# A decoder layer on eight cores: from piece 80 on, every second weight piece is issued by ACT's queue

## The chip, the cores and the metric

The kernel runs on the 8 cores of one Trainium2 chip. Each core has TensorE (PE), VectorE (DVE), ScalarE (ACT), GpSimd (POOL) and SyncE (SP), its own on-chip buffer, and 16 DMA engines that bring data from memory. A transfer is started by an instruction on the queue of SP, of ACT or of POOL. The metric is the device time in microseconds (us) of the slowest core. The cores do not talk to each other: each computes a part of the output.

## The reference, cut to what matters

One layer of a hybrid decoder over 256 positions of width 2048, all in float32:

```
u = rms_norm(h); proj = u @ w_in             # mLSTM heads and attention heads
mix = concat(mlstm(proj), attention(proj))
h = h + mix @ w_out
u2 = rms_norm(h)
h = h + (silu(u2 @ w_gate) * (u2 @ w_up)) @ w_down     # 2048 -> 5632 -> 2048
```

The three weights of the last line hold most of the bytes that a core reads.

## The kernel before

Core c holds 64 positions (c // 2) and half of the output columns (c % 2). The work of a core is cut into 348 chunks, and the weights into 174 pieces of two chunks; a piece is one 1 MB transfer (128 partitions of 8 KB). Pieces 0 to 63 are the input and output projections. From piece 64 on (chunk 128, `FFN0`) comes the feed-forward part: eleven groups, each with 4 gate pieces, 4 up pieces and, from the second group on, 2 down pieces, so ten pieces a group.

A piece lies in one of 23 slots of the on-chip buffer: `raw` (4), `raw_x` (5), `raw_b` (3), `raw_late` (7), `area_a` (2), `area_c` (1), `raw_own` (1). `SLOT[p]` is the slot of piece p, and `BEFORE[p]` the piece that had the slot until then. The plan is worked out ahead, in order of the pieces: each takes the slot that comes free first. From piece 77 on, 22 slots are in rotation and `BEFORE[p]` is p - 22. `piece_landed[slot]` tells that a piece has landed; `chunk_used` is counted up by PE after the last matmul of every chunk.

SP issues all weight pieces in order of p (L505). Ahead of each it waits until PE has used both chunks of `BEFORE[p]` (`wait_slot`). The last piece, 173, is issued in two halves (L500, L501). PE (`own_chunk`, matmul at L793) waits for a piece at its first chunk and multiplies its four tiles; a piece shows as eight matmul records. ACT's part in the feed-forward groups is small: it copies the gate sums out of PE's accumulator (L756) once the four gate pieces of a group are used, PE turns them (L932), ACT applies SiLU (L761); DVE does the same for the up sums and multiplies (L1478, L1485). ACT copies the last sums at the end (L766), DVE adds (L1491), and the output is stored.

ACT's program is written out chunk by chunk: for chunk s it runs what is due at s, `out_block` (L620) at the end of each block of the output projection.

Of the kernel before, what the change touches and what calls it, by code (L numbers as in the profile page):

```python
# [32 lines left out]
CHUNK = 2  # L33
# [69 lines left out]
N_PIECES = CHUNKS // CHUNK  # L103
# [23 lines left out]
SLOT, BEFORE, LANDING = [], [], []  # L127
# [14 lines left out]
for _p in range(N_PIECES):  # L142
    _slot, _before = _place(_p, _p, CHUNK * _p + CHUNK - (LEAD if CHUNK * _p in PLACE else 0))
    SLOT.append(_slot)
    BEFORE.append(_before)
    LANDING.append(SLOT.count(_slot))
KEY_USED = max(CHUNK * _p + CHUNK for _p in range(N_PIECES) if SLOT[_p] == KEY_SLOT)
A_EARLY = [max(CHUNK * _p + CHUNK for _p in range(A_LAST[i] + 1) if SLOT[_p] == A0_SLOT + i) for i in range(A_SLOTS)]

# [60 lines left out]
def build(nc, xw, norm1, params, consts, weights, out):  # L210
    with ExitStack() as ctx:
# [3 lines left out]
        def sem(name):  # L215
            return ctx.enter_context(nc.semaphore(name))
# [135 lines left out]
        piece_landed = [sem(f"piece_landed{i}") for i in range(SLOTS)]  # L352
# [5 lines left out]
        hi_ready, lo_ready, chunk_used = sem("hi_ready"), sem("lo_ready"), sem("chunk_used")  # L358
# [80 lines left out]
        @block.sync  # L439
        def _(sp):  # L440
            def load_x(n):
                sp.dma_start(x_in[:, CHUNK * n:CHUNK * n + CHUNK, :], xw[n]).then_inc(x_landed[n], 16)

            def tile_of(k, count):

                rows = weights[0, P // PIECE * k:P // PIECE * (k + count), :]
                if count == 1:
                    return rows.rearrange("a (b c) -> (a b) c", c=COLS)
                return rows.rearrange("(k a) (b c) -> (a b) k c", k=count, c=COLS)

            def wait_slot(slot, before, first_window):

                if before is not None:
                    last = CHUNK * before + CHUNK - 1
                    if last in PLACE:
                        sp.wait_ge(lo_ready, PLACE[last])
                    else:
                        sp.wait_ge(chunk_used, last + 1)
                if PIECES <= slot < PIECES + X_IN_SLOTS and before is None:

                    sp.wait_ge(u_lo, KD)
                    sp.wait_ge(own_scaled, 1)
                    sp.wait_ge(x_squared, KD)
                    sp.wait_ge(own_kept, 1)
                    sp.wait_ge(g_projected, 1)
                elif U0_SLOT <= slot < U0_SLOT + 4 and before is None:

                    sp.wait_ge(seen_summed, KD + 4 * (slot - U0_SLOT + 1))
                elif U0_SLOT + 4 <= slot < A0_SLOT and before is None:

                    sp.wait_ge(chunk_used, AK_END[1])
                elif A0_SLOT <= slot < KEY_SLOT and not first_window:

                    sp.wait_ge(ak_turned, 4)
                elif slot == KEY_SLOT and before is None:

                    sp.wait_ge(a_scored, APAIRS)
                elif slot == OWN_SLOT and before is None:

                    sp.wait_ge(chunk_used, AQ_END[1])  # L480
                    sp.wait_ge(aq_copied, 2)

            sp.dma_start(n1[:, :], norm1).then_inc(n1_landed, 16)
            for p in range(N_PIECES):
                wait_slot(SLOT[p], BEFORE[p], p <= A_LAST[SLOT[p] - A0_SLOT] if A0_SLOT <= SLOT[p] < KEY_SLOT else False)
                slot = piece_at(SLOT[p])
                half = CHUNK * COLS
                if p == 0:

                    for k in range(CHUNK):  # L490
                        cols = slice(COLS * k, COLS * k + COLS)
                        sp.dma_start(x_in[:, k:k + 1, :], xw[0, :, k:k + 1, :]).then_inc(x_landed[0] if k else x0_landed, 16)
                        sp.dma_start(slot[:, cols], tile_of(k, 1)).then_inc(tile_landed[k], 16)
                    load_x(1)
                    sp.dma_start(slot[:, half:2 * half].rearrange("p (k c) -> p k c", k=CHUNK), tile_of(CHUNK, CHUNK)).then_inc(
                        piece_landed[0], 16)
                    continue
                if p == N_PIECES - 1:

                    sp.dma_start(slot[:, 0:half], weights[p, :, 0:half]).then_inc(last_landed, 16)  # L500
                    sp.dma_start(slot[:, half:2 * half], weights[p, :, half:2 * half]).then_inc(piece_landed[SLOT[p]], 16)  # L501
                    continue
                if p < 4:
                    load_x(2 * p)
                sp.dma_start(slot, weights[p]).then_inc(piece_landed[SLOT[p]], 16)  # L505
                if p < 4:
                    load_x(2 * p + 1)
                if p == 2:
                    sp.dma_start(par[:, :], params).then_inc(fixed_landed, 16)
                if p == 3:  # L510
                    sp.dma_start(con[:, :], consts).then_inc(fixed_landed, 16)
            for i in range(2 * NBO - 1):

                sp.wait_ge(last_added, i + 1)
                cols = slice(i * COLS // 2, (i + 1) * COLS // 2)
                sp.dma_start(out[:, cols], total[:, cols]).then_inc(stored, 16)
            sp.wait_ge(stored, 16 * 2 * NBO)
# [34 lines left out]
        def _(act):  # L552
# [29 lines left out]
            def block_end(s, kind, n):  # L582

                if kind in ("MK", "MQ"):
                    return
                act.wait_ge(chunk_used, s)
                if kind == "MO":
                    act.wait_ge(r_copied, 1)
                    act.activation(o_sig[:, n, :], bank[BANKS[kind, n][0]][:, 0:MV], ACT.Sigmoid, scale=r_own).then_inc(o_ready, 1)
                elif kind == "AQ":  # L590
                    if n:

                        act.wait_ge(aq_roped, 1)
                        act.wait_ge(aq_turned, 1)
                    ps = bank[BANKS[kind, n][0]][:, 0:2 * AD].rearrange("p (n d) -> p n d", n=2)
                    act.activation(rotq, ps, ACT.Square, scale=r_own).then_inc(aq_squared, 1)
                    act.activation(tokq, ps, ACT.Copy, scale=r_own).then_inc(aq_copied, 1)
                elif kind == "MV":
                    ps = bank[MV_BANK][:, :].rearrange("p (n d) -> p n d", n=MP)
                    act.activation(hm_sq, ps, ACT.Square).then_inc(mix_squared, 1)  # L600
                    act.activation(hm[:, :, 0:MV], ps, ACT.Copy).then_inc(m_out, 1)
                elif kind == "AV":
                    ps = bank[AV_BANK][:, :].rearrange("p (n d) -> p n d", n=APAIRS)
                    act.activation(ha_sq, ps, ACT.Square).then_inc(mix_squared, 1)
                    act.activation(ha, ps, ACT.Copy).then_inc(a_out, 1)
                else:
                    if n:

                        act.wait_ge(ak_roped, n)
                    for j in range(NJ):  # L610
                        src = bank[BANKS[kind, n][j]][:, :].rearrange("p (h d) -> p h d", h=4)
                        ins = act.activation(tok[:, j, :, :], src, ACT.Copy, scale=r1[:, j:j + 1])
                    ins.then_inc(ak_copied, 1)

            def out_block(n):

# [12 lines left out]
            for s in range(FFN0):  # L629
# [111 lines left out]
                for n in range(NB):  # L741
                    if s == OUT_END[n]:
                        out_block(n)
                split(s + LEAD)
                if s < IN_CH:
                    square(s)
            for s in range(FFN0, CHUNKS):
                if s == OUT_END[NB - 1]:
                    out_block(NB - 1)
                for g in range(GROUPS):  # L750
                    if s == UP0[g]:
                        act.wait_ge(chunk_used, UP0[g])
                        if g:

                            act.wait_ge(gate_turned, g)
                        act.activation(gate_sb, bank[ffn_bank(g, 0)][:, :], ACT.Copy).then_inc(gate_copied, 1)  # L756
                    if s == UP0[g] + 3:
                        act.wait_ge(gate_turned, g + 1)
                        if g:
                            act.wait_ge(ff_ready, g)  # L760
                        act.activation(g_act, bank[6][:, 0:PIECE * T], ACT.Silu).then_inc(gated, 1)  # L761
# [816 lines left out]
```

## Time and profile before

| | |
|---|---|
| device time, median of 3 runs | 567.57 us (566.86 to 568.58) |
| profiled execution: device time | 567.21 us |
| profiled execution: span of the slowest core (core 7) | 565.2 us |
| spans of the eight cores | 560.2 to 565.2 us |
| busy in the span | PE 459.0 us, DVE 113.2, ACT 102.1, POOL 27.3 |
| moved by DMA | 186.09 MB, mean 329 GB/s |

The span runs from the first to the last instruction of a core; 2.0 us of the profiled execution's 567.21 lie around it. Busy time of PE counts overlapped matmuls once. The last digits of a run of this kernel are worth some tenths of a percent.

### The profile page before, as it was taken

The numbers are of one execution on the slowest core, as the hardware profiler recorded it, in microseconds if no ns is written. First come the engines' busy times: TensorE is split into PE (matmuls) and PEld (weight loads), VectorE is DVE, ScalarE is ACT, GpSimd is POOL, SyncE is SP. The second block draws the span as 40 slices with busy tenths as digits, with TensorE's granted clock in tenths as the row PEclk, the third lists the DMA queues.
The fourth block names the chain that finished last, engine by engine and source line by source line (L and its number), as shares of the span: only waits on it lengthen the run. The fifth ranks groups of instructions, "written<-read, shape, count | busy, mean of one in ns | idle before, by whom it ended". The sixth has DMA issues, their size and how long they took to land.

```text
span 565.2 us, 7141 instructions; the slowest of 8 cores (560.2 to 565.2 us)
## 1 busy us (share of the span) xinstructions
PE 459.0 (81%) x3082; PEld 252.7 (45%) x3082; DVE 113.2 (20%) x230; ACT 102.1 (18%) x188; POOL 27.3 (5%) x34
## 2 busy tenths in 40 slices
PE   4899899999999999999988676666666766657666
PEld 4899577877877857344322221212221222212122
DVE  3744553666343000120000000000000000000001
ACT  4741642443332212001000000000000000000000
POOL 0460000100100000120000000000000000000000
PEclk9999999999999999999998989999999899999999
DMA  7999999999999999999999999999999999999992
GB/s 211 337 344 337 322 343 347 344 336 342 337 334 343 350 331 345 333 343 330 339 348 343 327 346 339 342 346 340 337 337 341 339 340 331 339 348 346 335 306 93
DMA packets 27694, 186.09 MB, mean 329 GB/s; under 512 B 3216, under 2 KB 3856, under 8 KB 5648
## 3 DMA queue, kind: packets, MB, share of 16 engines
q1 hardware_dynamic: 27584, 185.58, 97.0%
q8 instruction: 24, 0.39, 0.3%
q10 hardware_dynamic: 80, 0.07, 0.0%
q14 instruction: 6, 0.05, 0.0%
HBM read 185.37 MB, written 0.26 MB: 328 GB/s over the span
## 4 chain that ended last, share of the span: by engine, by line
DMA 54%; PE 41%; DVE 2%; ACT 1%; SPq 1%; issue 0%; POOL 0%; DVEq 0%
DMA raw_late<-weights 24%; PE bank L793 13%; DMA raw_own<-weights 11%; PE bank L774 6%; DMA raw_b<-weights 6%; PE bank L775 6%; PE bank L776 6%; DMA raw_x<-weights 6%; DMA area_a<-weights 5%; PE bank L818 3%; PE bank L808 3%; DMA raw<-weights 2%; PE bank L1064 1%; PE bank L932 1%; DVE w_lo L1190 0%
## 5 line engine op out<-in xcount | busy, mean ns | idle before, releaser
L793 PE MATMUL bank<-raw_late,area_c 128*64 128x512 f32 x280 | 70.9, 626 | 29.3 <-DMA raw_late<-weights 29.3
L1478 DVE COPY area_e<-bank 128x512 f32<-128x512 f32 x11 | 7.6, 692 | 269.6 <-PE bank L793 269.6
L793 PE MATMUL bank<-raw_x,area_c 128*64 128x512 f32 x200 | 48.3, 600 | 14.8 <-DMA raw_x<-weights 14.7
L793 PEld LDWEIGHTS bank<-raw_late,area_c 128*64 128x64 f32 x280 | 19.3, 141 | 74.4 <-issue 43.8
L756 ACT ACTIVATE area_e<-bank 128x512 f32<-128x512 f32 x11 | 6.6, 597 | 252.1 <-PE bank L793 252.1
L793 PE MATMUL bank<-raw,area_c 128*64 128x512 f32 x160 | 38.4, 600 | 16.4 <-DMA raw<-weights 16.4
L793 PE MATMUL bank<-raw_b,area_c 128*64 128x512 f32 x120 | 29.4, 601 | 13.6 <-DMA raw_b<-weights 13.6
L793 PEld LDWEIGHTS bank<-raw_x,area_c 128*64 128x64 f32 x200 | 13.1, 137 | 43.7 <-issue 21.5
L793 PEld LDWEIGHTS bank<-raw,area_c 128*64 128x64 f32 x160 | 10.5, 137 | 41.5 <-issue 21.7
L793 PE MATMUL bank<-area_a,area_c 128*64 128x512 f32 x80 | 21.0, 646 | 9.2 <-DMA area_a<-weights 9.2
L774 PE MATMUL bank<-w_hi,u_store 128*128 128x512 f32 x64 | 26.1, 408 | 2.0 <-DVE w_lo L1190 2.0
L774 PE MATMUL bank<-u_store,w_hi 128*128 128x256 f32 x64 | 19.5, 305 | 9.7 <-DVE w_lo L1202 7.9
L776 PE MATMUL bank<-w_hi,u_store 128*128 128x512 f32 x64 | 25.1, 392 | 0.0
L775 PE MATMUL bank<-w_lo,u_store 128*128 128x512 f32 x64 | 25.0, 390 | 0.0
L793 PEld LDWEIGHTS bank<-raw_b,area_c 128*64 128x64 f32 x120 | 8.0, 136 | 31.4 <-issue 18.6
L1190 DVE TENSOR_TENSOR w_lo<-raw_x,w_hi 128x1024 fp32r<-128x1024 f32 x14 | 17.1, 1224 | 20.5 <-ACT w_hi L562 20.5
L932 PEld LDWEIGHTS bank<-sum_r,area_e 128*64 128x64 f32 x352 | 14.8, 138 | 11.5 <-issue 9.4
L775 PE MATMUL bank<-u_store,w_hi 128*128 128x256 f32 x64 | 19.2, 300 | 0.0
L562 ACT ACTIVATE w_hi<-raw_x 128x1024 fp32r<-128x1024 f32 x14 | 14.7, 1058 | 24.6 <-PE bank L776 19.4
L776 PE MATMUL bank<-u_store,w_lo 128*128 128x256 f32 x64 | 19.2, 299 | 0.0
L774 PEld LDWEIGHTS bank<-u_store,w_hi 128*128 128x128 f32 x64 | 13.4, 210 | 9.8 <-DVE u_store L1197 7.8
L536 POOL TENSOR_TENSOR seen<-seen 128x256 f32<-128x256 f32 x15 | 15.8, 1056 | 22.2 <-ACT seen L580 20.4
(242 smaller groups left out, 621.3 us busy)
## 6 DMA issues: line engine op xcount, KB each, us to landing
raw_x<-weights SPq DMA_DIRECT2D x45, 1024.0 KB, 32.8
raw<-weights SPq DMA_DIRECT2D x39, 1024.0 KB, 32.4
raw_late<-weights SPq DMA_DIRECT2D x39, 1024.0 KB, 33.4
raw_b<-weights SPq DMA_DIRECT2D x27, 1024.0 KB, 32.2
area_a<-weights SPq DMA_DIRECT2D x14, 1024.0 KB, 32.6
raw_own<-weights SPq DMA_DIRECT2D x7, 1024.0 KB, 33.1
raw_x<-xw SPq DMA_DIRECT2D x7, 256.0 KB, 10.9
area_c<-weights SPq DMA_DIRECT2D x1, 1024.0 KB, 22.7
```

What stands on the lines that cost most here:

```text
L536: pool.tensor_tensor(sum_sq, sum_sq, x_sq[:, kt % 3, :], ALU.add).then_inc(x_added, 1)
L562: act.activation(w_hi[:, i % DEPTH, :, :], chunk_at(c), ACT.Copy).then_inc(hi_ready, 1)
L756: act.activation(gate_sb, bank[ffn_bank(g, 0)][:, :], ACT.Copy).then_inc(gate_copied, 1)
L774: pe.matmul(ps, s_hi, m_hi, start=start, stop=False, skip_group_check=skip)
L775: pe.matmul(ps, s_hi, m_lo, start=False, stop=False, skip_group_check=skip)
L776: return pe.matmul(ps, s_lo, m_hi, start=False, stop=stop, skip_group_check=skip)
L793: mm = pe.matmul(ps[T * k:T * k + T, :], tile(k), w[:, k, :], start=start and T * k >= added, stop=stop, skip_group_check=added > 0)
L808: mm = pe.matmul(bank[MV_BANK][T * i:T * i + T, MV * k:MV * k + MV], seen_m[:, kt % SEEN, head:head + T], w[:, k, MV * i:MV * i + MV], sta ...
L818: mm = pe.matmul(bank[AV_BANK][T * i:T * i + T, AD * n:AD * n + AD], seen_a[:, kt % 2, T * head:T * head + T], w[:, n // 2, AD * (head % 4 ...
L932: mm = pe.matmul(ps[T * i:T * i + T, T * k:T * k + T], source[:, P * k + T * i:P * k + T * i + T], scale, start=True, stop=True)
L1190: dve.tensor_tensor(w_lo[:, i % DEPTH, :, :], chunk_at(c), w_hi[:, i % DEPTH, :, :].bitcast(F32), ALU.subtract).then_inc(lo_ready, 1)
L1478: dve.tensor_copy(up_sb, bank[ffn_bank(g, 1)][:, :]).then_inc(up_copied, 1)
```

## The change

The pieces with even number from 80 to 170, 46 of them, are left out of SP's loop and issued by ACT. SP keeps the odd ones, and 172 and 173 at the end. ACT issues piece p at the chunk at which its slot is due to come free, after a wait for that chunk, between the other things that its program has there.

```
+BY_ACT = [p for p in range(80, N_PIECES - 2, 2) if BEFORE[p] is not None]
...
             for p in range(N_PIECES):
+                if p in BY_ACT:
+                    continue
                 wait_slot(SLOT[p], BEFORE[p], p <= A_LAST[SLOT[p] - A0_SLOT] if A0_SLOT <= SLOT[p] < KEY_SLOT else False)
...
+            def load_pieces(s):
+
+                for p in BY_ACT:
+                    if CHUNK * BEFORE[p] + CHUNK == s:
+                        act.wait_ge(chunk_used, s)
+                        act.dma_start(piece_at(SLOT[p]), weights[p]).then_inc(piece_landed[SLOT[p]], 16)
...
                     if s == OUT_END[n]:
                         out_block(n)
                 split(s + LEAD)
+                load_pieces(s)
                 if s < IN_CH:
                     square(s)
             for s in range(FFN0, CHUNKS):
+                load_pieces(s)
                 if s == OUT_END[NB - 1]:
                     out_block(NB - 1)
```

On ACT, the place is the end of the output projection and the first feed-forward group: the copies of `out_block` into `own_sb`, the gate copy into `area_e` and SiLU into `o_sig`. Before:

```order
L620 ACTIVATE own_sb<-bank 128x512 [waits chunk_used] x2
L620 ACTIVATE own_sb<-bank 128x512 [waits h_turned,chunk_used] x2
L756 ACTIVATE area_e<-bank 128x512 [waits chunk_used]
L761 ACT_TABLE_LOAD
L761 ACTIVATE o_sig<-bank 128x256 [waits gate_turned]
L756 ACTIVATE area_e<-bank 128x512 [waits gate_turned,chunk_used]
```

And of the change, whose first DMA row is piece 80 (its lines are numbered a little higher, L620 is L631 there, L756 is L769):

```order
L631 ACTIVATE own_sb<-bank 128x512 [waits chunk_used]
L624 DMA raw<-weights 128x2048 [waits chunk_used]
L631 ACTIVATE own_sb<-bank 128x512 [waits chunk_used]
L624 DMA raw_late<-weights 128x2048 [waits chunk_used]
L631 ACTIVATE own_sb<-bank 128x512 [waits h_turned,chunk_used]
L624 DMA raw_own<-weights 128x2048 [waits chunk_used]
L631 ACTIVATE own_sb<-bank 128x512 [waits h_turned,chunk_used]
L624 DMA raw_x<-weights 128x2048 [waits chunk_used]
L624 DMA raw_late<-weights 128x2048 [waits chunk_used]
L769 ACTIVATE area_e<-bank 128x512 [waits chunk_used]
L624 DMA raw_late<-weights 128x2048 [waits chunk_used]
```

Five issues per ten pieces stand between ACT's copies now, each with its own wait for `chunk_used`; the order of the copies is as before.

On SP, the place is the end of its program: the last pieces and the stores of the output. Before:

```order
L505 DMA raw<-weights 128x2048 [waits chunk_used] x4
L505 DMA raw_x<-weights 128x2048 [waits chunk_used]
L505 DMA raw_late<-weights 128x2048 [waits chunk_used]
L505 DMA raw_x<-weights 128x2048 [waits chunk_used]
L505 DMA raw_own<-weights 128x2048 [waits chunk_used]
L500 DMA raw_late<-weights 128x1024 [waits chunk_used]
L501 DMA raw_late<-weights 128x1024
```

And of the change:

```order
L509 DMA raw<-weights 128x2048 [waits chunk_used] x2
L509 DMA raw_x<-weights 128x2048 [waits chunk_used] x2
L509 DMA raw_own<-weights 128x2048 [waits chunk_used]
L504 DMA raw_late<-weights 128x1024 [waits chunk_used]
L505 DMA raw_late<-weights 128x1024
```

Of pieces 165 to 173, SP now issues 165, 167, 169, 171, 172 and the halves of 173; 166, 168 and 170 have moved to ACT.

## Rows read from the trace of the kernel before

**Rows 1.** The page: first line, busy times, chain that ended last by engine.

```profile
span 565.2 us, 7141 instructions; the slowest of 8 cores (560.2 to 565.2 us)
...
PE 459.0 (81%) x3082; PEld 252.7 (45%) x3082; DVE 113.2 (20%) x230; ACT 102.1 (18%) x188; POOL 27.3 (5%) x34
...
DMA 54%; PE 41%; DVE 2%; ACT 1%; SPq 1%; issue 0%; POOL 0%; DVEq 0%
```

**Rows 2.** Busy time by stretch: length, each engine's busy time, clock, DMA share.

```profile
core 7: us, PE busy (x) PEld busy (x) DVE busy (x) ACT busy (x) POOL busy (x), PEclk, DMA share, GB/s
...
200.00:240.00 40.00, 40.00 (x306) 22.98 (x304) 3.68 (x10) 7.06 (x12) 1.86 (x2) 1.00 1.00 337
...
400.00:440.00 40.00, 24.97 (x132) 7.76 (x134) 1.12 (x2) 0.98 (x2) 0.00 (x0) 1.00 0.99 337
```

**Rows 3.** By stretch, matmuls and weight loads of L793 alone.

```profile
300.00:400.00 100.00, 62.79 (x256) 16.28 (x256) 1.00 1.00 340
400.00:500.00 100.00, 61.84 (x254) 16.32 (x256) 1.00 1.00 338
```

**Rows 4.** Timeline of PE: start, length, instructions, idle time before them.

```profile
298.03 1.94 PE L793 MATMUL bank<-raw_late,area_c 128*64 128x512 f32 x8 [0.91 <-DMA raw_late<-weights]
```

**Rows 5.** Who waited for whom: total us, times, longest us.

```profile
PE bank L793 <- DMA raw_late<-weights: 30.0, 27, 1.8
...
PEld bank L774 <- issue: 17.7, 22, 7.3
```

**Rows 6.** Timeline of ACT: gate copies of groups 1, 2, 6 and 7 (from 0).

```profile
272.38 0.60 ACT L756 ACTIVATE area_e<-bank 128x512 f32<-128x512 f32 x1 [12.26 <-PE bank L793]
...
290.63 0.60 ACT L756 ACTIVATE area_e<-bank 128x512 f32<-128x512 f32 x1 [15.69 <-PE bank L793]
...
413.00 0.60 ACT L756 ACTIVATE area_e<-bank 128x512 f32<-128x512 f32 x1 [27.72 <-PE bank L793]
...
444.50 0.60 ACT L756 ACTIVATE area_e<-bank 128x512 f32<-128x512 f32 x1 [27.28 <-PE bank L793]
```

**Rows 7.** Timeline of SP's queue: pieces 70, 83 and 107.

```profile
212.18 0.33 SPq L505 DMA_DIRECT2D raw_late<-weights  x1
...
243.17 7.00 SPq L505 DMA_DIRECT2D raw_x<-weights  x1
...
316.86 8.52 SPq L505 DMA_DIRECT2D raw_late<-weights  x1
```

**Rows 8.** What touches raw from 237.0 to 239.0 us: piece 80's issue.

```profile
L505 SPq DMA_DIRECT2D raw<-weights x1: 2199/2199/2199, 237.1 to 237.1; - x1
...
DMA to landing us min/median/max: 33.5/33.5/33.5
```

**Rows 9.** DMA queues: packets, MB, share of 16 engines.

```profile
q1 hardware_dynamic: 27584, 185.58, 97.0%
q8 instruction: 24, 0.39, 0.3%
q10 hardware_dynamic: 80, 0.07, 0.0%
```

**Rows 10.** Timeline of the last stretch: weight load and last sums' copy.

```profile
560.16 0.35 PEld L793 LDWEIGHTS bank<-raw_late,area_c 128*64 128x64 f32 x4 [0.51 <-DMA raw_late<-weights]
...
561.43 0.65 ACT L766 ACTIVATE own_sb<-bank 64x256 f32<-64x256 f32 x2 [1.06 <-PE bank L793]
```

**Rows 11.** By stretch near the end, PE alone.

```profile
520.00:540.00 20.00, 12.32 (x66) 1.00 0.99 340
540.00:561.00 21.00, 15.59 (x96) 1.00 0.61 210
```

**Rows 12.** Spans and granted clock by core.

```profile
core 0: 561.0 us, clock 0.997
...
core 6: 565.2 us, clock 0.991
core 7: 565.2 us, clock 1.000
```

More of the change, by code:

```diff
@@ L146 @@
     LANDING.append(SLOT.count(_slot))
+BY_ACT = [p for p in range(80, N_PIECES - 2, 2) if BEFORE[p] is not None]
 KEY_USED = max(CHUNK * _p + CHUNK for _p in range(N_PIECES) if SLOT[_p] == KEY_SLOT)
@@ L484, in _ @@
             for p in range(N_PIECES):
+                if p in BY_ACT:
+                    continue
                 wait_slot(SLOT[p], BEFORE[p], p <= A_LAST[SLOT[p] - A0_SLOT] if A0_SLOT <= SLOT[p] < KEY_SLOT else False)
@@ L613, in block_end, with load_pieces @@
                     ins.then_inc(ak_copied, 1)
+            def load_pieces(s):
+                for p in BY_ACT:
+                    if CHUNK * BEFORE[p] + CHUNK == s:
+                        act.wait_ge(chunk_used, s)
+                        act.dma_start(piece_at(SLOT[p]), weights[p]).then_inc(piece_landed[SLOT[p]], 16)
             def out_block(n):
@@ L744, in _ @@
                 split(s + LEAD)
+                load_pieces(s)
                 if s < IN_CH:
@@ L747, in _ @@
             for s in range(FFN0, CHUNKS):
+                load_pieces(s)
                 if s == OUT_END[NB - 1]:
```

## The prediction

> **What bounds the kernel now.** I read the page first. PE is busy 81% of the span, but the chain that ended last is 54% DMA and 41% PE [rows 1], so neither alone tells the bound; the stretches do. From 200 to 240 us PE is busy all 40 us; from 400 to 440 us only 25 of 40, while the DMA engines are busy 1.00 and 0.99 of both and move 337 GB/s in both [rows 2]. So the DMA engines have work at every moment, and up to 240 us PE lives on pieces that landed ahead of their use; by 298 us it waits for its pieces [rows 4], 27 times for those of `raw_late` alone, 30.0 us in all [rows 5].
>
> The pace follows from counts. In 100 us PE does 256 matmul records of L793 [rows 3], eight of them a piece [rows 4], so 32 pieces: **3.125 us a piece**. That is DMA's pace. PE's own is read where it does not wait: between the gate copies of groups 1 and 2 lie ten pieces and 18.25 us, **1.825 us a piece**; between those of groups 6 and 7, 31.5 us for ten [rows 6]. A piece for which PE waits costs it the 1.94 us of its eight records and the wake-up [rows 4], say 2.0 us from landing to use.
>
> SP's queue is the third thing to read. At 212 us an issue takes 0.33 us, later up to 7.0 or 8.5 us [rows 7], although the slot of the piece is long free: SP stands in the issue itself until the queue has room. Piece 80 lands 33.5 us after its issue at 237.1 us [rows 8], so there are 33.5 / 3.125 = 10.72 pieces in the queue with it and 9.72 ahead of it (the rest of 70, and 71 to 79).
>
> **The change, part by part.** *Removed:* 46 issues from SP. SP's standing still delays nobody, as the queue behind it holds ten pieces; worth 0. If it did not, the DMA share of 1.00 [rows 2] would show a hole.
>
> *Added on ACT:* 46 issues, at 0.33 us each where a queue has room [rows 7]: 15 us over 290 us on an engine that is busy 1 us in 40 there [rows 2]. Behind an issue stand the gate copy and SiLU, for which PE waits two chunks later, about a piece's 1.825 us. So 0.33 us is covered, and without that cover the five issues of a group would cost 1.7 us, against 31.25 - 18.25 = 13.0 us that PE has to spare in a group. The wait for `chunk_used` of an issue asks for nothing that the copies after it don't ask for. Taken as 0.
>
> *Moved, and the term that decides:* ACT's queue is a second one into the same 16 engines, and it is empty when piece 80 is put in. The trace of before shows two of the weight kind never at once: the other hardware queue, q10, carries the 80 packets of the last store only [rows 9]. The ends: either the engines take packets in order of arrival, so that piece 80 waits behind 70 to 79 as now, and nothing changes; or they share between the queues that have work, each piece takes twice as long, and two run at once. The nearest row is q8, which brings instructions: 24 packets, 0.39 MB [rows 9], that is 63 bytes for each of PE's 2 x 3082 instructions [rows 1], while q1 holds 30 us of work, and the longest time in which PE's loads sat with nothing to wait for is 7.3 us [rows 5]. Fetching ahead could hide some of that, but it fits sharing better than arrival. I take halves.
>
> The Trainium skill ("DMA: Bandwidth & Descriptors", section on queues, rings and completion order) says that each DMA engine takes turns between the queue rows that have work, a packet at a time. No run here shows it yet; by that rule the sum is the one below, with equal packets on both sides.
>
> With halves, a piece of either queue takes 6.25 us:
> - SP's piece 79 lands at 237.1 + 9.72 x 6.25 = 297.9 us instead of about 267, and 75 at 272.9, by when PE is through with it now (the gate copy at 272.38 follows it) [rows 6]. So PE waits from there on, some 20 us sooner than now. This costs no DMA time: the engines are as busy as before.
> - ACT's pieces meanwhile run ahead. Slots come free every 2 x 1.825 us for ACT, faster than its queue serves, so the queue does not run dry; when PE gets to 80, nearly ten ACT pieces lie there. From then on PE uses one piece of each queue in 6.25 us, and the lead stays.
> - ACT's last, 170, is its 46th: 237.1 + 46 x 6.25 = 524.6 us. SP's 151 (the 36th after 79) lands at 237.1 + 45.72 x 6.25 = 522.9 us and is used by 524.9.
> - Now SP's queue has the engines alone: 0.73 of piece 153 is left, which lands at 526.9 and is used by 528.9. After that every SP piece lands 3.125 us behind the last, but PE has **two** pieces to do with each, one of SP's and one of ACT's that lies there since long: 2 x 1.825 = 3.65 us. PE falls behind and sets the end: 20 pieces, 154 to 173, 36.5 us, until 565.4 us.
> - Before, the last half piece landed just before 560.16, and its sums are copied from 561.43 on [rows 10]. What follows is as before. So **+4.0 us**.
>
> The bytes are the same and land by the same time, 526.9 + 11 x 3.125 = 561.3 us. The loss is that PE's work on ACT's last ten pieces, which could have been done while SP's were landing, is put off into the tail.
>
> The size has two bounds. The engines don't end together: in the last 21 us only 0.61 of them are busy, at 210 GB/s, against 0.99 just before [rows 11], so the last pieces of before came quicker than 3.125. With a mean pace to the end, (560.1 - 237.1) / (9.72 + 94) = 3.114 us, the same steps give 564.3, +2.9 us. If ACT's queue got more than half, its lead would end at its eleven slots, one more than here: +4.3 us at most.
>
> The sum against the profiled execution: span 565.2 + 4.0 = 569.2 us, and the 2.0 us around it, 571.2; the median of the runs is 0.4 above the profiled one, and I forecast **571.4 us**, with its own range 570.0 to 572.8.
>
> **The rivals.**
> *Nothing changes: 567.5 us.* Order of arrival, or ACT's queue gets less than half. For: SP's queue holds ten pieces and ACT's one or two (eleven slots less the ten that lie landed), and if the engines served by what is queued, ACT would get no lead. If ACT's share is 46 / 103.72 = 0.44, both queues end together, and no tail is left; that share, against 0.5, is the point from which it decides. Against: q8. It shows in piece 80's landing: about 270 us by order of arrival, 243 by halves.
> In the Trainium skill the same page, in its section on issuing engines, says that DMAs issued from several engines run on the same 16 and interleave, and that this saves only the issue time on the sequencer. Taken alone, that rule gives this rival's time, 567.5 us.
>
> *The rate changes.* Two pieces read at once may suit the memory better or worse: 1% of the 324 us from piece 80 on is 3.2 us, so 564.3 alone with no tail, or 574.6 with it. For: cores 0 and 7 differ by 0.75% at the same program [rows 12]. Against: the rate is 337 to 340 GB/s whatever the stretch [rows 2, 3].
>
> *ACT stands in its issues as SP does.* With 6.25 us or more in each of five issues a group, a group would take over 31.25 us and ACT would set the pace; at SP's 7.0 [rows 7], nine groups of 35 us cost 9 x 3.75 = 34 us, 602 us. Against: SP stands because its queue is full at ten; ACT's holds one or two, and cannot hold more than its slots, eleven.
>
> **How the numbers follow.** Halves with the tail 0.66; nothing changes 0.23; a better rate 0.06; a worse rate or a standing ACT 0.05. 0.3% of 567.57 is 1.7 us, about what a measurement can tell from no change. Nearly all of the first case is slower by more than that, and the last: 0.68. The no-change case stays within it but for a few hundredths: same 0.23, faster 0.09. The range reaches down into the no-change case, to 567.0, and up to 573.4, for the tail with a slightly worse rate; about 2 in 10 lie outside.
>
> **What would show it.** Right: q10 carries 46 pieces; piece 80 lands about 6 us after its issue; SP's pieces take some 60 us to land and ACT's some 10; PE's waits for DMA name SP's slots alone; in the last 36 us PE does not wait for DMA at all; the last gate copies are 18 us apart; the last copy of sums starts about 565. Wrong: ACT's pieces take over 30 us to land, or PE still waits for every piece in the last 20 us, or the copies of ACT come late.

## The result, and the profile after

The changed kernel takes **571.52 us** (median of 12 runs), the kernel before 568.0 us in the same session; the ratio is 1.0068, with a 95% interval of 1.0052 to 1.0083. Slower, then, by 0.7%: 3.9 us by the ratio. The profiled execution took 571.68 us, its span 569.7.

The page first: its first line and busy times, the chain that ended last, two of the queues, and the issues to one slot kind by queue.

```profile
span 569.7 us, 7137 instructions; the slowest of 8 cores (563.7 to 569.7 us)
...
PE 473.9 (83%) x3082; PEld 258.9 (45%) x3082; DVE 113.0 (20%) x230; ACT 102.6 (18%) x188; POOL 27.2 (5%) x34
...
q1 hardware_dynamic: 20960, 137.34, 71.9%
q10 hardware_dynamic: 6704, 48.30, 24.7%
...
PE 66%; DMA 16%; another core or an unknown queue 13%; DVE 2%; ACT 1%; issue 1%; SPq 1%; POOL 0%; DVEq 0%
...
raw_late<-weights SPq DMA_DIRECT2D x22, 1024.0 KB, 57.9
raw_late<-weights ACTq DMA_DIRECT2D x17, 1024.0 KB, 19.9
```

The chain turned from 54% DMA and 41% PE [rows 1] to 66% PE and 16% DMA: it now runs back from the end through PE's own work. q10, which carried 80 packets before [rows 9], carries 6704. A piece of SP's takes about 58 us to land, one of ACT's 20; before, piece 80 took 33.5 [rows 8].

Which stretch made PE the chain's end is read by stretches, as in [rows 2, 11] (length, busy time of PE, PEld, DVE, ACT and POOL, granted clock, DMA share, GB/s):

```profile
280.00:320.00 40.00, 26.51 (x116) 7.94 (x118) 1.12 (x2) 1.10 (x3) 0.00 (x0) 0.79 1.00 340
400.00:440.00 40.00, 28.33 (x140) 9.18 (x142) 1.12 (x2) 1.29 (x3) 0.00 (x0) 0.91 1.00 339
520.00:540.00 20.00, 15.59 (x86) 5.30 (x84) 0.00 (x0) 0.98 (x2) 0.00 (x0) 1.00 0.99 340
540.00:561.00 21.00, 21.00 (x140) 7.68 (x138) 2.23 (x4) 0.98 (x2) 0.00 (x0) 1.00 0.69 237
561.00:566.00 5.00, 5.00 (x24) 1.44 (x20) 0.75 (x2) 0.66 (x2) 0.00 (x0) 1.00 0.00 0
```

The DMA engines move 339 to 340 GB/s, as before. From 540 to 561 us PE was busy 15.59 of 21 us before [rows 11]; now all 21, and another 5.0 us after it, when DMA has nothing left to bring. That last row is where the loss shows: matmuls that run alone.

Where the wait ends shows in PE's timeline (start, length, instructions, idle time before them and what ended it), first in the middle of the two-queue stretch and then in the tail:

```profile
400.82 2.91 PE L806 MATMUL bank<-raw_x,area_c 128*64 128x512 f32 x8 [3.14 <-DMA raw_x<-weights]
403.51 2.66 PE L806 MATMUL bank<-raw_late,area_c 128*64 128x512 f32 x8
...
525.64 1.94 PE L806 MATMUL bank<-raw_x,area_c 128*64 128x512 f32 x8 [2.71 <-DMA raw_x<-weights]
...
530.99 3.65 PE L806 MATMUL bank<-raw_late,area_c 128*64 128x512 f32 x16 [1.70 <-DMA raw_late<-weights]
...
564.12 1.89 PE L806 MATMUL bank<-raw_late,area_c 128*64 128x512 f32 x8
```

PE waits once for a pair: for SP's piece (`raw_x` at 400.82), and ACT's behind it (403.51) has been lying there. The wait at 530.99 us, for piece 155, is the last of a matmul for DMA. From there to the end PE runs without a gap.

ACT's timeline gives the end (compare [rows 6, 10]): the last two gate copies, and the last copy of sums.

```profile
532.98 0.60 ACT L769 ACTIVATE area_e<-bank 128x512 f32<-128x512 f32 x1 [27.34 <-PE bank L806]
...
551.23 0.60 ACT L769 ACTIVATE area_e<-bank 128x512 f32<-128x512 f32 x1 [15.69 <-PE bank L806]
...
566.06 0.65 ACT L779 ACTIVATE own_sb<-bank 64x256 f32<-64x256 f32 x2 [1.06 <-PE bank L806]
```

The gate copies stand 18.25 us apart, which is PE's own pace for ten pieces, where DMA's pace gave 31.5 us [rows 6]. The last copy starts at 566.06 instead of 561.43 us [rows 10]: +4.6 us on this core. The mean of the eight spans went from 562.2 to 566.4 us, and the single cores differ: from 0.1 us more (core 6) to 7.3 (core 5). On each of the eight, though, PE is now behind: from the landing of the last weight piece to the start of the last copy of sums it was 1.2 to 1.4 us before and is 2.1 to 6.4 us now. By core (compare [rows 12]):

```profile
core 0: 566.4 us, clock 0.957
...
core 7: 569.7 us, clock 0.942
```

In the two sessions of the experiments below some cores of every kernel, the one before included, ran some 10 us longer than the others at a lower granted clock (0.81 from 80 to 160 us where they were traced), so that there a ratio by the slowest core says little.

### The profile page after: what moved, and what is told of

The parts are those of the page before. It is cut to its first block, busy times and chain, and to the rows that moved or that the text cites. A ratio compares the mean times of both kernels' runs of the same rounds, so it can differ in the third digit from the quotient of the medians.

```text
span 569.7 us, 7137 instructions; the slowest of 8 cores (563.7 to 569.7 us)
## 1 busy us (share of the span) xinstructions
PE 473.9 (83%) x3082; PEld 258.9 (45%) x3082; DVE 113.0 (20%) x230; ACT 102.6 (18%) x188; POOL 27.2 (5%) x34
## 4 chain that ended last, share of the span: by engine, by line
PE 66%; DMA 16%; another core or an unknown queue 13%; DVE 2%; ACT 1%; issue 1%; SPq 1%; POOL 0%; DVEq 0%
PE bank L806 38%; DMA area_a<-weights 8%; PE bank L787 6%; DMA raw_x<-weights 6%; PE bank L788 6%; PE bank L789 6%; PE bank L831 3%; PE bank L821 3%; PE bank L945 2%; DMA raw<-weights 2%; PE bank L1077 1%; DVE w_lo L1203 0%; POOL small L533 0%; ACT w_hi L566 0%
## 5 line engine op out<-in xcount | busy, mean ns | idle before, releaser
L806 PE MATMUL bank<-raw_late,area_c 128*64 128x512 f32 x280 | 74.8, 664 | 19.6 <-DMA raw_late<-weights 19.6
L806 PE MATMUL bank<-raw_x,area_c 128*64 128x512 f32 x200 | 52.2, 642 | 27.7 <-DMA raw_x<-weights 27.7
L806 PE MATMUL bank<-raw,area_c 128*64 128x512 f32 x160 | 45.9, 721 | 17.4 <-DMA raw<-weights 17.4
L769 ACT ACTIVATE area_e<-bank 128x512 f32<-128x512 f32 x11 | 6.6, 598 | 269.1 <-PE bank L806 269.1
L806 PEld LDWEIGHTS bank<-raw_late,area_c 128*64 128x64 f32 x280 | 21.5, 150 | 64.6 <-issue 36.6
L806 PEld LDWEIGHTS bank<-raw,area_c 128*64 128x64 f32 x160 | 12.7, 160 | 46.4 <-DMA raw<-weights 23.3
L787 PE MATMUL bank<-u_store,w_hi 128*128 128x256 f32 x64 | 19.5, 305 | 8.6 <-DVE w_lo L1215 7.6
L566 ACT ACTIVATE w_hi<-raw_x 128x1024 fp32r<-128x1024 f32 x14 | 14.7, 1060 | 26.2 <-PE bank L789 19.6
L540 POOL TENSOR_TENSOR seen<-seen 128x256 f32<-128x256 f32 x15 | 15.8, 1051 | 21.3 <-ACT seen L584 19.6
```

Source lines behind the costliest of these rows:

```text
L540: pool.tensor_tensor(sum_sq, sum_sq, x_sq[:, kt % 3, :], ALU.add).then_inc(x_added, 1)
L566: act.activation(w_hi[:, i % DEPTH, :, :], chunk_at(c), ACT.Copy).then_inc(hi_ready, 1)
L787: pe.matmul(ps, s_hi, m_hi, start=start, stop=False, skip_group_check=skip)
L806: mm = pe.matmul(ps[T * k:T * k + T, :], tile(k), w[:, k, :], start=start and T * k >= added, stop=stop, skip_group_check=added > 0)
```

## The experiments

Two theories fit the result so far. **Lead and tail** is that of the prediction: ACT's pieces land ahead of SP's, and PE's work on those that lie there when ACT's queue ends falls into the tail, so that only what lies there at the end counts. **A price per piece** is the rival: each piece that ACT issues costs something wherever it stands (an issue on ACT, a late copy, the lower granted clock of the stretch above), so that the loss goes with their number. The edits are made on the changed kernel; three change which pieces ACT issues, two when it issues them.

Beside the ratios of the slowest core two figures are compared. One is the median of the core spans under 568 us; those of the kernel before lie from 558 to 565 us and, on the longer cores, from 566 us on. The other is read from the trace of each of the eight cores of the profiled execution: the time from the landing of the last weight piece to the start of ACT's last copy of sums. It was 1.2 to 1.4 us in the first profile of the kernel before, which was not traced again.

| kernel | pieces by ACT | ratio to before, 95% | spans under 568 us | median span, against before | last landing to last copy, us, by core |
|---|---|---|---|---|---|
| before, first session | 0 | | 134 of 232 | 561.0 | |
| e1_until_160 | 41 | 1.0062 [1.0014, 1.0111] | 46 of 104 | 561.2, +0.2 | 1.3 on six, 2.1, 4.1 |
| e2_from_150 | 11 | 1.0084 [1.0042, 1.0126] | 26 of 96 | 564.6, +3.6 | 4.4 to 6.3 |
| e3_wait_12 | 46 | 1.0185 [1.0115, 1.0256] | 28 of 64 | 561.7, +0.7 | 2.7 to 3.9 on four, 7.4 to 10.7 on four |
| e4_wait_16 | 46 | 1.0082 [1.0044, 1.0120] | 45 of 104 | 563.4, +2.4 | 2.8 to 7.5 |
| before, second session | 0 | | 47 of 88 | 560.6 | |
| f1_change | 46 | 1.0252 [1.0191, 1.0312] | 12 of 56 | 564.3, +3.7 | 2.0 to 5.5 |
| f2_until_166 | 44 | 1.0181 [1.0110, 1.0252] | 27 of 64 | 561.4, +0.8 | 1.2 to 1.3 on six, 7.1, 7.9 |
| f3_from_150 | 11 | 1.0215 [1.0175, 1.0255] | 29 of 64 | 564.6, +4.0 | 4.4 to 6.0 |
| f4_wait_12 | 46 | 1.0301 [1.0195, 1.0407] | 24 of 48 | 563.0, +2.4 | 3.5, 4.0, 7.3 to 10.4 on six |

The ratios go by the slowest core of each run, nearly always one of the longer ones. By them every kernel here is slower than the one before; most of their intervals overlap, and they separate no theories. The median spans do, with a limit: the cut at 568 us takes the upper end of the slower kernels away, so their losses are rather too small here. The change itself, run again as f1, shows +3.7 us by them (from only 12 of 56 spans), against 3.9 us by the first ratio. The last column has no such cut.

**e1: ACT's share ends six pieces earlier.**

```
-BY_ACT = [p for p in range(80, N_PIECES - 2, 2) if BEFORE[p] is not None]
+BY_ACT = [p for p in range(80, 162, 2) if BEFORE[p] is not None]
```

> ACT issues the even pieces 80 to 160 only, 41 of the 46; SP issues all from 161 on. Theory of lead and tail: ACT's queue ends some 30 us sooner, SP then has the engines alone for twice as many pieces, the ACT pieces that lie ready are used up well before the end, and PE waits for DMA again at the last piece: 0 to +0.5 us against the kernel before. Rival, that each piece on a second queue costs (issue on ACT, a lower rate, PE's lower granted clock while it works in pairs): 41/46 of the change's +3.9, so +3.4 us.

Measured: +0.2 us, with 41 of the 46 pieces still issued by ACT. A price per piece would have left nearly all of the loss. On core 0 (span 561.6 us) PE's timeline shows the tail caught up:

```profile
551.64 1.94 PE L806 MATMUL bank<-raw_x,area_c 128*64 128x512 f32 x8 [0.34 <-DMA raw_x<-weights]
554.34 1.94 PE L806 MATMUL bank<-raw_own,area_c 128*64 128x512 f32 x8 [0.75 <-DMA raw_own<-weights]
```

PE waits for DMA again right up to the last pieces, so DMA sets the end as it did before; on six of the eight cores the last copy starts 1.3 us after the last landing. The exceptions are cores 6 (4.1 us) and 7 (2.1 us). Their granted clock from 540 to 561 us was 0.81, against 0.91 to 1.00 on the other six, and core 6 is busy there nearly all the time:

```profile
540.00:561.00 21.00, 20.92 (x108) 6.65 (x104) 1.86 (x4) 1.66 (x5) 0.00 (x0) 0.81 0.60 202
```

Core 0's row from 300 to 400 us, in the stretch with two queues:

```profile
300.00:400.00 100.00, 73.69 (x360) 23.73 (x358) 3.35 (x6) 3.05 (x7) 0.00 (x0) 0.88 0.99 342
```

The granted clock is 0.88 there, and this core's tail shows nothing lost by it: PE was waiting for DMA anyway. That takes the clock of the middle stretch out of the list of causes.

**e2 and f3: only the last eleven pieces by ACT** (the same kernel in either session).

```
-BY_ACT = [p for p in range(80, N_PIECES - 2, 2) if BEFORE[p] is not None]
+BY_ACT = [p for p in range(150, N_PIECES - 2, 2) if BEFORE[p] is not None]
```

> ACT issues the even pieces 150 to 170 only, 11 of the 46. Theory of lead and tail: the slots of these pieces come free up to 35 us ahead of the time at which SP gets to them, ACT's empty queue takes half the engines at once, all eleven land early and SP's are put off into the tail: as large as with 46 pieces or a little larger, +4 to +5 us. Rival, a cost for each piece on the second queue: 11/46 of +3.9, so +0.9 us.

> Eleven pieces by ACT (even, 150 to 170) on another run of chip time. Theory of lead and tail: +4 to +5 us, the last piece used four to six us after it lands. Rival, a cost for each piece: +0.9 us.

Measured: +3.6 us (e2, a little under what was expected) and +4.0 us (f3), the whole loss with a quarter of the pieces; the rival priced these at +0.9. On all sixteen cores of the two profiles the last copy starts 4.4 to 6.3 us after the last landing, with a granted clock of 1.00 from 540 to 561 us. On core 0 of f3 (span 564.7 us) PE's last wait of a matmul for DMA, and ACT's last gate copy and last copy of sums:

```profile
519.06 1.94 PE L806 MATMUL bank<-raw_late,area_c 128*64 128x512 f32 x8 [0.31 <-DMA raw_late<-weights]
```

```profile
546.16 0.60 ACT L769 ACTIVATE area_e<-bank 128x512 f32<-128x512 f32 x1 [15.69 <-PE bank L806]
...
560.98 0.65 ACT L779 ACTIVATE own_sb<-bank 64x256 f32<-64x256 f32 x2 [1.06 <-PE bank L806]
```

It is the tail of the change: 42 us of PE without such a wait. A lead of a few pieces is enough, however late it began.

**e3, f4 and e4: ACT issues later.** Instead of as soon as the slot is free, ACT issues a piece twelve (e3, f4) or sixteen (e4) pieces ahead of its use, which leaves room for six or eight of ACT's pieces, landed and in flight together.

```
-                    if CHUNK * BEFORE[p] + CHUNK == s:
+                    if CHUNK * (p - 12) == s:
```

> The same 46 pieces by ACT, but each is issued only when PE has used the piece 12 before it, where the change waits for the piece 22 before. Theory of lead and tail: ACT's pieces land some 13 us ahead of use instead of some 49, the lead is two pieces instead of eight, and of the loss about a quarter is left: +0.5 to +1.5 us. Rival, a cost for each piece on the second queue: the same 46 issues, so +3.9 us.

> As the one with 12, but with the piece 16 before. Theory of lead and tail: ACT's pieces land some 30 us ahead of use, a lead of four to five pieces: between the two others, +2 to +3 us. Rival, a cost for each piece on the second queue: +3.9 us.

> All 46 by ACT, each issued when PE has used the piece 12 before it. Theory of lead and tail: +0.5 to +1.5 us, the last piece used 2 to 3 us after it lands. Rival, a cost for each piece: +3.9 us.

Measured: +0.7 us (e3), +2.4 us (e4) and +2.4 us (f4, which misses what was expected of it). All 46 pieces still go by ACT, so e3 speaks against a price per piece as e1 does. DMA from 300 to 500 us on core 0 of e3 (packets, MB and share of each queue; pieces, KB and us to landing):

```profile
q1 hardware_dynamic: 4668, 33.98, 52.1%
q10 hardware_dynamic: 4668, 33.95, 47.3%
...
raw_x<-weights SPq DMA_DIRECT2D x12, 1024.0 KB, 62.6
raw_late<-weights ACTq DMA_DIRECT2D x12, 1024.0 KB, 29.0
```

The queues still share by halves, but a piece of ACT's is on its way 29.0 us, 4.6 times the 6.25 us a piece: of the six, most are in flight and one or two lie landed. With eight allowed, more can lie there, and the loss by the median spans is larger; but seven of e4's eight cores also have a granted clock of 0.81 to 0.92 from 540 to 561 us, so the difference of e4 and e3 is not the lead's alone. e3's own remainder, and f4's miss, have a sign in the tail of core 0 of e3:

```profile
540.00:561.00 21.00, 19.19 (x102) 6.24 (x98) 2.61 (x6) 2.29 (x6) 0.00 (x0) 0.81 0.63 211
```

There the granted clock is 0.81, where the change had 1.00, and PE's pace in the tail is slower with it; on cores 1 to 3 of e3 it is 0.78 to 0.80.

On the other four cores of e3 and on six of f4 the late issue has a price of its own. On core 0 of f4 a piece of ACT's took 38.1 us to land near the end, and twelve pieces at 3.125 us are only 37.5. There all 35 of PE's waits for a piece end as one of ACT's lands, SP's pieces lie ready, and ACT's last piece lands at 565.5 us, with the very last of SP's. PE's last such wait is then

```profile
561.88 2.33 PE L806 MATMUL bank<-raw,area_c 128*64 128x512 f32 x8 [0.48 <-DMA raw<-weights]
```

and PE works on without one until 575.25 us; the last copy starts 9.8 us after the last landing. It is the same tail with the queues changed over, which no expectation had foreseen, and it goes with e3 and f4 having the largest ratios of their sessions. How much of it is the clock (0.78 on this core from 540 to 561 us) no run took apart.

**f1 and f2: the change again, and ACT's share ended two pieces earlier**, to find where the tail begins to cost.

```
-BY_ACT = [p for p in range(80, N_PIECES - 2, 2) if BEFORE[p] is not None]
+BY_ACT = [p for p in range(80, 168, 2) if BEFORE[p] is not None]
```

> The change itself again, beside the next three on one chip. Both theories: +3.9 us, by a last piece that lands when it did before and that PE uses four to six us later (1.3 before).

> ACT issues the even pieces 80 to 166, 44 of the 46; of ACT's pieces only 168 and 170 go back to SP. Theory of lead and tail: SP's tail grows by two pieces that nobody has brought ahead, 6.25 us more of landing for PE to catch up in, and the last pieces are again used as they land: 0 to +1 us, the last piece used 1.3 to 2 us after it lands. Rival, a cost for each piece on the second queue: 44/46 of +3.9, so +3.7 us.

Measured: f1 +3.7, f2 +0.8 by the median spans. On six of f2's eight cores the last copy starts 1.2 to 1.3 us after the last landing, as in the kernel before, so two pieces less on ACT, 168 and 170, take the loss away there; f1 has 2.0 to 5.5 us, where four to six were expected. On core 0 of f2 (span 560.9 us) the weight load of the last piece, as in [rows 10]:

```profile
556.10 0.32 PEld L806 LDWEIGHTS bank<-raw_late,area_c 128*64 128x64 f32 x4 [0.54 <-DMA raw_late<-weights]
```

PE has caught up just there, at the last half piece: this is the edge. Cores 2 and 3 of f2 fall on its other side (7.1 and 7.9 us after the last landing; the span of core 2 is 565.2 us). From 520 to 540 us, core 0 first, then core 2:

```profile
520.00:540.00 20.00, 20.00 (x120) 7.12 (x118) 1.12 (x2) 0.98 (x2) 0.00 (x0) 0.98 1.00 341
```

```profile
520.00:540.00 20.00, 20.00 (x106) 6.71 (x104) 1.12 (x2) 0.98 (x2) 0.00 (x0) 0.81 1.00 343
```

Both PEs are busy all the time and both get 341 to 343 GB/s, but core 2 has a granted clock of 0.81 and does 106 matmul records instead of 120. In the tail, where PE sets the end, the clock counts; in the middle it does not.

None of these kernels beat the kernel before. Ending ACT's share at 160 comes back to it by the median span and on six of eight traced cores, and that is the best that was found; by the slowest core, which is the metric, it is still 0.6% slower (0.1 to 1.1%), and what makes that up was not shown.

## Why the prediction was right, and where it missed

**The mechanism held.** Two queues do share the engines by halves. DMA from 300 to 500 us in the change:

```profile
q1 hardware_dynamic: 4635, 33.73, 50.3%
q10 hardware_dynamic: 4640, 33.82, 49.3%
...
raw_x<-weights SPq DMA_DIRECT2D x12, 1024.0 KB, 64.1
raw_late<-weights ACTq DMA_DIRECT2D x12, 1024.0 KB, 19.5
```

4635 packets against 4640, at 338 GB/s together. The Trainium skill's rule ("DMA: Bandwidth & Descriptors", section on queues, rings and completion order), that an engine takes turns by packet between the queue rows with work, agrees with these counts. The rule of the same page's section on issuing engines, that a second issuer saves only issue time, agrees with the rate but not with the rival's time that was drawn from it: the bytes came no sooner and no later, their order changed, and the order cost 3.9 us.

**The rate did not change.** 338 GB/s; and the last piece lands at 559.67 us, where the kernel before had it at 560.12. From that landing to the last copy of sums it was 1.31 us before and is 6.39 us now. That 5.1 us is the loss, less the 0.45 us by which it landed sooner: the +4.6 us of the last copy.

**The tail's size was right, its place off by two pieces.** The forecast had PE setting the end from piece 154 on, with 153 used at 528.9 us; the last wait is for 155, which starts at 530.99. At the forecast pace 155 would have started at 528.9 + 1.825 = 530.7. So PE is behind the forecast by 0.3 us there, and the last copy (566.06 against 565.4) by 0.7. The balance is the same as forecast: at 531 us PE has 19 pieces to do, 19 x 1.825 = 34.7 us, and DMA needs only 29 us more to bring all that is missing.

**Mis-sized: ACT's lead and its queue.** "Nearly ten" pieces were to lie landed, one or two in the queue, some 10 us to land. Measured 19.5 us, so 19.5 / 6.25 = three in the queue, and eight of the eleven slots landed. The start is where it went off: piece 80 was to land about 6 us after its issue and took 11.7. DMA in the first 3.8 us after that issue, and in the next 4:

```profile
q1 hardware_dynamic: 176, 1.28, 101.8%
...
raw<-weights ACTq DMA_DIRECT2D x1, 1024.0 KB, 11.7
```

```profile
q1 hardware_dynamic: 91, 0.66, 53.6%
q10 hardware_dynamic: 73, 0.60, 44.6%
```

For some 4 us after the issue at 237.6 us no packet of q10 moves at all; then halves set in. The forecast let it take turns at once. ACT's pieces stayed behind the forecast: its last, 170, was issued at 510.09 us and landed 20.6 us later, at 530.7, not at 524.6 as forecast; SP's 151 landed at 519.1 instead of 522.9. The two errors nearly cancel in the sum: with ACT's queue ending 6 us later, SP is further along, but PE has the same work left against the same landing. The forecast did not have these errors, so that they cancel is luck, and so is an agreement to 0.1 us (571.4 against 571.52) when the eight spans moved by 0.1 to 7.3 us.

**The issues on ACT cost nothing**, as forecast. They take 0.33 to 0.39 us, so ACT never stands in one:

```profile
510.09 0.33 ACTq L624 DMA_DIRECT2D raw_late<-weights  x1
```

**The waits went to SP's pieces**, also as forecast: `raw_x` is named 14 times with 27.7 us and `raw_late` ten times with 19.6, against 27 times and 30.0 us for `raw_late` alone [rows 5]. A slot kind does not tell the queue, since both queues fill `raw_late`; the landings do. All 37 waits of PE's matmuls for a piece, 77.8 us in all, end as a piece of SP's lands.

**Not foreseen: the granted clock.** It was to stay at 1.00 [rows 2, 3] and fell to 0.79 to 0.91 in the two-queue stretch. It cost nothing there (e1), and in the profiled tail it was 1.00 again; with 0.81 in the tail the loss would have been larger (cores 2 and 3 of f2).

**The rivals.** Order of arrival fell with q10's half share. A changed rate fell with 338 GB/s. ACT standing in its issues fell with 0.33 us. Of the two theories after the result, the price per piece fell with e1, e3 and f2 (41, 46 and 44 pieces, +0.2 to +0.8 us) and with e2 and f3 (eleven pieces, the whole loss); the landings say the same on the cores with a granted clock near 1.00 in the tail.

## What to carry to other kernels

Where DMA's rate is the bound and one queue brings pieces in the order of their use, a second queue adds no rate; it turns one order into two, and whichever queue runs ahead leaves its consumer work to do when nothing is left to land. Before splitting such a stream, compare at the time at which the second queue ends what the consumer still has to do with what the DMA still has to bring (here 34.7 us against 29), and let the second queue end early enough that the consumer catches up. Holding the second queue back instead can turn the lead round (e3, f4). A busy time that rises while the kernel gets no faster, as PE's did here (473.9 against 459.0 us for the same 3082 matmuls), is no gain: some of these matmuls only took longer, as the eight at 400.82.

## What the runs showed of the hardware

- **A queue joining late waits first.** With SP's queue at work, the first packet of ACT's queue moved 3.95 us after the issue, and 3.5 to 4.2 us after it on all 48 traced cores of e1, e2, e3, f1, f2 and f3; once both ran, the share was even (50.3% and 49.3% over 200 us). With nothing left on SP's queue, the last store on the same ACT queue moved its first packet 1.15 us after its issue (567.25 us). Why it waits no run shows.
- **The granted clock fell with the pattern of the waits.** Before, PE waited up to 1.8 us for each piece [rows 5] and the granted clock was 0.99 to 1.00; with pairs of pieces and single waits of up to 3.6 us it was 0.79 in one stretch and 0.91 in another, that is, part of the time at 1.2 instead of 2.4 GHz. The eight matmuls at 400.82 took 2.91 us instead of 1.94. No run changed the waits alone, so that they are the cause is argued and not shown. The Trainium skill ("TensorE: Matmul & The Clock Gate", section on HAM oscillation) tells of a kernel in which a wait for DMA in every step throttles the clock again and again. The rows of the change agree; in the kernel before PE also waited at every piece, more briefly, and its clock stayed up.
- **The engines end apart.** In the 21 us from 540 us on, the DMA share is 0.69 with two queues and was 0.61 with one [rows 11], though both kernels land their last piece at about 560 us. With one queue it was 0.88 from 548 to 551 us, 0.53 and 0.17 in the next three us each, and 0.05 from 557 to 560; with two it is 1.00, 0.79, 0.27 and 0.07.
